# Two residual blocks on one core: the unused TensorE products, their buffer and its wait removed

## The edit

The calls of `stay_busy`, the function, the buffer `FILL`, VectorE's copy that filled it and TensorE's wait for that copy are taken out. The semaphore that counted the copy counts one less. Parameters that only carried the counts go too. All other instructions keep their order.

```diff
--- before.py
+++ after.py
...
         FLAG = sb("overflow_flag", [128, 2], I32)
-        FILL = sb("fill", [128, 128], F32R)
         ident, ones = CS[:, 0:128], CS[:, 256:384]
...
         ret_values, ret_squared = sem("retention_values"), sem("retention_squared")
-        EPS_MADE, FILL_MADE, STICK_MADE = 1, 2, 3
+        EPS_MADE, STICK_MADE = 1, 2
         stick_scored, stick_log = sem("stick_scored"), sem("stick_log1p")
...
                 self.scale = 1.0 if name == "a0" else HD ** -0.5
-                self.idle = {"a0": (0, 0, 0, 0), "b0": (0, 0, 0, 0)}.get(name, (4, 11, 0, 0))
                 self.items = [self.item(i, P) for i in range(count)]
...
-            def stay_busy(bank, count):
-
-                for _ in range(count):
-                    eng.matmul(B[bank][:, :], FILL[:, :], FILL[:, :].unsqueeze(1).to_broadcast([128, 4, 128]),
-                               start=True, stop=True, skip_group_check=True)
-
-            def turn(name, source, busy=()):
+            def turn(name, source):
...
                     x = first + i
-                    if i >= 4 and busy:
-                        stay_busy(4, busy[i - 4])
                     if x >= 4:
...
-            def features_of_x(first=0, busy=12):
+            def features_of_x(first=0):
                 for tb in range(TB):
-                    stay_busy(0, 0 if tb else busy)
                     normed_n[0] += 1
...
-            def turn_normed(name, busy=()):
+            def turn_normed(name):
...
                 eng.wait_ge(normed, normed_n[0])
-                turn(name, lambda i, tb: NB[:, tb, i * 128:(i + 1) * 128], busy)
+                turn(name, lambda i, tb: NB[:, tb, i * 128:(i + 1) * 128])
...
                     if 1 <= t <= n:
-                        if t <= 5:
-                            stay_busy(4, pairs.idle[min(t, 2)])
                         turn_weights(t - 1)
                     if pairs.deep and t >= 2:
-                        if t == n + 1:
-                            stay_busy(0, pairs.idle[3])
                         weighted_values(t - 2)
                     between(t)
-                stay_busy(4, pairs.idle[0])
...
                             eng.wait_ge(diff_copied, h - 1)
-                        stay_busy(4 + h % 2, {0: 9, 6: 6}.get(h, 0))
                         eng.wait_ge(diff_joined, 2 * (h + 1))
...
                     ada_part(15, 1, 6)
-                stay_busy(0, 0 if l == 0 else 5)
                 hot = ST[:, 256:264].rearrange("p (t g) -> p t g", t=TB)
...
                     modulate(15, 6, at=260)
-                stay_busy(0, 2 if l == 0 else 4)
                 eng.wait_ge(rows_by_vector, 6 * l + 2)
...
                 combine_weights()
-                stay_busy(0, 6)
                 eng.wait_ge(mod_taken, 16 + 8 * l)
...
             turns_taken("mem1")
-            eng.wait_ge(consts_made, FILL_MADE)
             ada_parts(2, 4)
             modulate(1, 7)
-            stay_busy(0, 2)
             ada_part(3, 0, 5)
             modulate(2, 6, 1)
-            stay_busy(0, 3)
             ada_part(3, 1, 5)
-            stay_busy(0, 3)
             modulate(3, 7, 2)
             eng.wait_ge(mod_taken, 4)
-            turn_normed("a0h1", (2, 2, 1, 1))
+            turn_normed("a0h1")
             P0 = pview(EVEN_IN)
...
             mem_steps(16, [half_of(B[5], i, 512) for i in range(2)])
-            turn_normed("a1h1", (2, 2, 2, 2))
+            turn_normed("a1h1")
...
             eng.wait_ge(copied["act"], chunks[st["odd_in"][-1][1][-1]]["done"])
-            stay_busy(0, 4)
             turn("a1qk", lambda i, tb: P1[:, tb, i * 128:(i + 1) * 128])
...
                 if 1 <= t <= STICKS:
-                    stay_busy(4, 9 if t == 1 else 0)
                     eng.wait_ge(stick_logs, t)
...
                 if t >= 2:
-                    if t == STICKS + 1:
-                        stay_busy(0, 10)
                     eng.wait_ge(stick_probs, t - 1)
...
                     modulate(19 + t // 2, 7, 19 + t // 2)
-            stay_busy(0, 11)
             eng.wait_ge(mod_taken, 24)
...
                         mem_steps((8, 4)[tb], halves)
-                    else:
-                        stay_busy(0, (16, 3)[tb])
                 fresh_x = features_of_rows(4, before_rows)
...
             eng.wait_ge(consts_loaded, CONSTS)
-            eng.tensor_copy(FILL[:, :], ones).then_inc(consts_made, 1)
             take_turned("mem0", lambda i: MEM_HT[0][:, i, :], lambda i: (GM[:, 10, i:i + 1], None))
```

## The program it belongs to

```python
# first block: per layer a mixer (retention and attention, or stick-breaking attention), then 16 grouped experts
    x = x + g1 * mix
    h = rms_norm(x, norm2_g[layer]) * (1.0 + sc2) + sh2
    x = x + g2 * grouped_moe(h, router_w, router_b, exp_w_gate[layer],
                             exp_w_up[layer], exp_w_down[layer])
...
# second block: per layer a mixer, attention over 256 memory rows, then a SwiGLU layer
        x = x + rms_norm_2(y, g[1])
        mem_n = rms_norm_2(mem, mem_norm_g[layer])
        y = memory_cross_attention(rms_norm_2(x, g[2]), mem_n, ca_wq[layer], ca_wk[layer], ca_wv[layer], ca_wo[layer])
        x = x + rms_norm_2(y, g[3])
        y = swiglu(rms_norm_2(x, g[4]), ffn_wg[layer], ffn_wu[layer], ffn_wd[layer])
        x = x + rms_norm_2(y, g[5])
```

## The kernel as it stood

| what | value |
| --- | --- |
| time, median of 3 runs | 1704.32 us (1702.22 to 1704.79) |
| time of the profiled execution | 1701.71 us |
| its span | 1699.9 us |
| granted TensorE clock, mean share of full speed | 0.991 |
| busy: TensorE matmul / VectorE / ScalarE | 1644.4 us (97%) / 1277.6 us (75%) / 1094.6 us (64%) |
| chain of work that ended last | TensorE 80%, VectorE 7%, ScalarE 7%, issue 4%, DMA 2% |
| products of the buffer of ones (L846) | 143, 42.6 us busy, 0.3 us idle before them |

### One profiled run, no edit

The page is one execution under the profiler, slowest core; times in us unless marked ns, Lnnn a source line. Parts: engine busy times, 40 slices in busy tenths (PEclk is TensorE's granted clock), DMA queues, the critical chain, the costliest instruction groups (busy, mean ns, idle before and its releaser), DMA issues.

```text
span 1699.9 us, 24919 instructions
## 1 busy us (share of the span) xinstructions
PE 1644.4 (97%) x8451; PEld 1330.7 (78%) x8451; DVE 1277.6 (75%) x2068; ACT 1094.6 (64%) x1696; POOL 13.6 (1%) x28
## 2 busy tenths in 40 slices
PE   6999999999999999999999999899999998999998
PEld 3885788888878768888888788588888786878887
DVE  3975698988987587889889866767666767676665
ACT  4546588887874374888879775766444667664443
POOL 1000000000000000000000000000000000000000
PEclk9999899999999998999999999999999999999999
DMA  9888498999986664889899855025555562335552
GB/s 358 315 326 323 173 365 321 390 327 351 361 305 247 223 197 150 291 325 384 321 376 346 321 183 198 19 106 189 183 195 175 192 219 75 124 124 189 182 197 74
DMA packets 113569, 413.36 MB, mean 243 GB/s; under 512 B 13184, under 2 KB 13232, under 8 KB 113104
## 3 DMA queue, kind: packets, MB, share of 16 engines
q1 hardware_dynamic: 110208, 400.74, 65.3%
q0 software_dynamic: 2016, 9.10, 1.6%
q10 hardware_dynamic: 1264, 2.48, 0.4%
HBM read 411.21 MB, written 1.05 MB: 243 GB/s over the span
## 4 chain that ended last, share of the span: by engine, by line
PE 80%; DVE 7%; ACT 7%; issue 4%; DMA 2%; DVEq 0%; ACTq 0%
PE banks L829 18%; PE banks L831 17%; PE banks L830 17%; PE banks L1755 10%; PE banks L1756 5%; DVE weights_low L2526 3%; ACT qk_features L2112 1%; PE banks L1059 1%; PE banks L859 1%; PE banks L1018 1%; ACT scratch L2045 1%; PE banks L846 1%; ACT weights_high L2204 1%; DMA ada_bias_features<-in_ada_b_fm 1%; PE banks L1123 1%
## 5 line engine op out<-in xcount | busy, mean ns | idle before, releaser
L2526 DVE TENSOR_TENSOR weights_low<-weight_ring,weights_high 128x1024 fp32r<-128x1024 f32 (+1 forms) x656 | 770.3, 1217 | 125.3 <-ACT weights_high L1849 64.6
L829 PE MATMUL banks<-weights_high,features_parts 128*128 128x512 f32 (+1 forms) x1472 | 584.6, 397 | 6.5 <-DVE weights_low L2526 2.3
L831 PE MATMUL banks<-weights_high,features_parts 128*128 128x512 f32 (+1 forms) x1472 | 573.5, 390 | 0.0
L830 PE MATMUL banks<-weights_low,features_parts 128*128 128x512 f32 (+1 forms) x1472 | 572.5, 389 | 0.0
L2204 ACT ACTIVATE weights_high<-weight_ring 128x1024 fp32r<-128x1024 f32 x384 | 392.5, 1060 | 80.9 <-PE banks L831 57.0
L829 PEld LDWEIGHTS banks<-weights_high,features_parts 128*128 128x128 f32 x1472 | 276.8, 188 | 73.9 <-issue 9.8
L831 PEld LDWEIGHTS banks<-weights_high,features_parts 128*128 128x128 f32 x1472 | 276.6, 188 | 59.1
L830 PEld LDWEIGHTS banks<-weights_low,features_parts 128*128 128x128 f32 x1472 | 277.2, 188 | 53.8 <-issue 0.7
L1755 PE MATMUL banks<-features_parts,weights_high 128*128 128x512 f32 x704 | 250.6, 400 | 1.1 <-DVE features_parts L2668 1.1
L1849 ACT ACTIVATE weights_high<-weight_ring 128x1024 fp32r<-128x1024 f32 (+1 forms) x176 | 176.7, 1044 | 105.8 <-PE banks L831 40.3
L1756 PE MATMUL banks<-features_parts,weights_low 128*128 128x256 f32 x704 | 197.7, 281 | 0.0
(11 more groups left out here) (427 smaller groups left out, 1622.6 us busy)
## 6 DMA issues: line engine op xcount, KB each, us to landing
weight_ring<-in_exp_w_gate SPq DMA_DIRECT2D x128, 512.0 KB, 5.1
weight_ring<-in_exp_w_up SPq DMA_DIRECT2D x128, 512.0 KB, 5.1
weight_ring<-in_exp_w_down SPq DMA_DIRECT2D x128, 512.0 KB, 5.2
weight_ring<-in_ada_w SPq DMA_DIRECT2D x84, 512.0 KB, 5.5
weight_ring<-in_ffn_wg SPq DMA_DIRECT2D x44, 512.0 KB, 4.0
weight_ring<-in_ffn_wu SPq DMA_DIRECT2D x44, 512.0 KB, 4.5
weight_ring<-in_ffn_wd SPq DMA_DIRECT2D x44, 512.0 KB, 4.1
weight_ring<-in_even_w_in SPq DMA_DIRECT2D x28, 512.0 KB, 6.0
```

Source lines behind the costliest of these rows:

```text
L829: eng.matmul(dst, lh, rh, start=first, stop=False, **kw)
L830: eng.matmul(dst, lh, rl, start=False, stop=False, **kw)
L831: mm = eng.matmul(dst, ll, rh, start=False, stop=last, **kw)
L2526: V(half_of(low(s), i, size), half_of(slot(n), i, size), half_of(high(s), i, size).bitcast(F32), ALU.subtract)\
```

## Timing with the edit

The kernel needs nearly the same time, 0.23% more.

The kernel without the products takes 1706.35 us (median of 18 runs, 1702.59 to 1709.69), the kernel before 1703.18 us (18 runs, 1696.96 to 1706.09). The ratio is 1.0023, 95% interval [1.0015, 1.0032]: slower by 3.9 us (2.6 to 5.5).

What follows compares the result with a forecast made beforehand. The prediction took TensorE to bound the kernel, busy for 97% of the span and carrying 80% of the chain that ended last. Its sum was 1704 - 5 + 14 = 1713 us, range 1702 to 1726 us.

Steps and rivals of the forecast that it cites:

- The mechanism: TensorE's waits: products there mostly cost nothing; without them the clock drops to 1.2 GHz and 512-column products start 0.43 us apart, not 0.23.
- the size of the loss, 14 us: Waits left empty: lower clock costs 11 us at some seven places plus about 3 us within attention.
- seven falls of the clock at 1.6 us each: Around memory attentions, stick-breaking attention and last feed-forward layer: some seven places start the next projection at 1.2 GHz, 11 us.
- 3 us more within the attentions: Within attention: transposes and sums run at half speed in a chain with the other engines, about 3 us lost.
- The price of a fall: Projection behind an emptied wait: products start 0.43 us apart instead of 0.23 for about 3 us, some 1.6 us lost.
- The gain, 5 us: Over some dozen places where products outlast the wait behind them: 0.3 to 0.5 us back at each, about 5 us.
- The first 40 us should lose nothing: Start of the kernel: it follows the DMA, so removing the products there costs 0 us.
- The strongest way to the other side: All places: real transposes keep the clock up, only the 5 us gain shows, 1699 us; faster by over 0.2% had chance 0.15.

Runs made afterwards that it cites:

- run 67: Not a label: in "per run 67 us", the time at the lower clock per run with all 143 products removed, against 29 us before; measured 1706.35 us.

## Afterwards

### Why the prediction was right in its direction and wrong in its size

**What it said.** 1713 us, 9 us slower: 143 products out of TensorE's queue win back about 5 us where they outlast the wait behind them, and cost 14 us because TensorE falls to its lower clock in the waits that are now empty, 11 us at seven places that begin a projection slowly and 3 us within the attentions. Measured were 1706.35 us against 1703.18 us, slower by 2.6 to 5.5 us (ratio 1.0023).

**The main cause.** The change is slower because TensorE spends more time at 1.2 GHz behind waits that nothing fills any more: per run 67 us instead of 29 us, by the mean granted clock of 0.9803 and 0.9915. Products of 512 columns start 0.43 us apart there instead of 0.23. With 118 of the products removed and 25 kept where they were too many, the kernel took 1707.70 us against 1701.88, a ratio of 1.0030 [1.0017, 1.0043]. In the traces of the eight kernels, the clock fell at these places only where the products were out (in the two routings it falls earlier with them too), and behind the first routing work moved later over a place only where it fell. Among the runs of the unchanged kernel alone, time and time at the lower clock go together as well: 0.39 us longer per us of it, correlation 0.86 over 58 runs.

**The mechanism held.** That products ahead of a wait cost little or nothing at most places, that the clock falls when they go, and that a fall is paid in product spacing, all show in the traces: ahead of the last feed-forward layer TensorE now waits 3.96 us, and the clock there is 0.50 instead of 1.00.

**The step that failed is the size of the loss, 14 us:** seven falls of the clock at 1.6 us each, and 3 us more within the attentions. Measured were about 5 us, from the kernel with 118 products removed (2.9 to 7.3 us), and by least squares over all the kernels timed an estimate of 6 us. Fewer places fell: beside the start there are eight where the clock was seen to fall, and four of them fell in the profiled execution of the full change, five with 118 products removed, six with all but the first 14 removed. Behind two waits of the same 2.81 us, in one execution and with the same work, it fell in the memory attention of the first layer and not in that of the second; the first layer's fell in all four traces without its products, the second's in two. The price of a fall was about right: 0.7 to 2.6 us, most of them 1.3 to 1.8. The 3 us on top did not show as a loss of their own: in the memory attention of the first layer the slow transposes are the fall itself, eight of them take 1.97 us instead of 1.18, and the whole place costs 1.3 us. Five falls of some 1.5 us would still be 7.5 us (an estimate); what is between that and the 5 to 6 us timed is open.

The Trainium skill, TensorE: Matmul & The Clock Gate, section Terms, gives the penalty as about the time throttled times (1 - K/N), where K of every N clock pulses pass; that is one half at this level. The runs of the unchanged kernel come near with 0.39; the 18 runs of the full change have 0.19 among themselves, and its 38 us more would be 19 us by the page (an estimate), where the loss was 5 to 6 us.

**The gain, 5 us, was of the right kind.** It was assumed to be 0.3 to 0.5 us at each of a dozen places and sits at few: with 25 products removed ahead of the odd mixer's transposes and at the end of stick-breaking attention the kernel took 1699.37 us against 1702.93 (0.9981 [0.9970, 0.9993]), 3.2 us faster. Ten products there had held real work up from 635.16 to 637.43 us, and eleven behind them held the output projection until 640.91 us, though its features were ready at 639.21. In three of the four traces without these products the clock then fell, and left 0.6 of 2.2 us. Eight products in the odd mixer's input held work up by 0.7 us: that much is won in each of the four traces without them.

**"The first 40 us should lose nothing" held in time.** Removing the 14 products there alone left the time as it was (0.9998 [0.9987, 1.0009]), although the clock fell there and the trace has the work of 44 us 1.9 us late; up to 1.5 us lie inside the interval. The reason given, that the start follows the DMA, was not shown: the lag of the trace still stands at 160 us, and where it goes is open.

**The strongest way to the other side**, that real transposes keep the clock up and only the gain is seen, did not come: the mean clock was 0.978 to 0.983 in all 18 runs of the change, and 0.987 to 0.995 in the 58 runs of the kernel before.

### What to carry to other kernels

Filling TensorE's waits with unused products is worth it place by place, and is judged by two things in the profile: the clock behind the wait when they are out, and whether real work stands right behind them without an idle time before it when they are in; the second means that they may be too many. Here the fastest of the kernels timed keeps 118 of 143; by the traces the eight in the odd mixer's input could go as well, which was not timed. Since a fall of the clock differs from one execution to the next, price such places by timed runs with the products removed alone, and by the mean granted clock of many runs, not by one trace.

### What the runs showed that was not expected

- The clock can fall in dense work: after a wait of 1.68 us six products ran 0.23 us apart, and only then 0.43 us.
- Two equal waits of 2.81 us in one execution were followed by different clocks.
- The unchanged kernel meets falls that no place explains: its profiled execution has one at 503 us that the profiles of the full change and of four of the six other kernels do not have.
- Ten to fourteen us at half the clock in the start, from about 30 us on, cost no measurable time at the end (0.9998 [0.9987, 1.0009]).
